# Differential attention with keys on the partitions, the two maps combined by the ratio of their sums

## The diff under test

The scores are computed with keys on the partitions: a slot makes 128 keys of both maps for 512 queries. The exponentials of 8 pairs of key tiles stay in SBUF (14 pair buffers, 2048 columns each). The sums over the keys are made by TensorE, by matmuls with 32 columns of ones on the left, four of them on the four quarters of the array's columns (`tile_position`). When a head's scores are through, the sums go through a matmul with `sel1` and `sel2`, a logarithm and an exponential to give the factor -lambda * (sum of map 1) / (sum of map 2); VectorE multiplies map 2 by it and adds map 1, and TensorE multiplies the result with V, 512 queries at a time. The common factor 1 / (sum of map 1) is left out, since the norm of the head cancels it; `O_E` (eps times the square of the sum) keeps the norm's epsilon in step. A head has 18 slots instead of 16, the weight ring 4 buffers instead of 5, and all weight loads are issued from the SP queue. The transposing DMA, the row sums of ScalarE and the scaling of both maps are gone. Removed lines of the functions above are left out of the diff.

```diff
-O_P = (0, 4096)
-O_A = (8192, 10240, 12288)
-O_AT = (14336, 18432, 22528)
...
-NRING = 5
+NPAIR = 14
+O_P = 0
...
+O_LH, O_L1, O_L2, O_C, O_E = 83456, 84480, 85504, 86528, 87552
+NRING = 4
+O_RING = 88064
...
 LAG = 2
-GATE_AT = 132
-NSLOT = 148
+GATE_AT = 150
+NSLOT = 166
...
+        def MM(out, lhsT, rhs, start, stop, reads, writes, tp=None):
+            if tp is None:
+                P.op("pe", lambda e: e.matmul(out, lhsT=lhsT, rhs=rhs, start=start, stop=stop), reads, writes)
+            else:
+                P.op("pe", lambda e: e.matmul(out, lhsT=lhsT, rhs=rhs, start=start, stop=stop, tile_position=tp), reads, writes)
...
-                wadd((s, qc, "down", i), wb_down[i], 4096, [("wdown", i)], "pool")
+                wadd((s, qc, "down", i), wb_down[i], 4096, [("wdown", i)], "sp")
...
+            DMA("sp", ovb(O_QD[i], 512), q_d[h][:, qc * 512:(qc + 1) * 512], ("qd", i), [("qs", h)], ovc(O_QD[i], 512))
+            DMA("sp", ovb(O_KD[i], 2048), k_d[h], ("kd", i), [("ks", h)], ovc(O_KD[i], 2048))
 
         def load_v(h):
             i = h % 2
             DMA("sp", ovb(O_V[i], 2048), v_d[h].rearrange("p k d -> p (k d)"), ("v", i), [("vs", h // 4)], ovc(O_V[i], 2048))
 
...
+        B_S, B_O = 4, 5
+
+        def slot_item(i):
+            h, u = i // 18, i % 18
+            if u == 4:
+                return ("c", h - 1, 0) if 1 <= h <= 8 else None
+            if u == 5:
+                return ("m", h - 2, 0) if 2 <= h <= 8 else None
+            if h >= 8:
+                return None
+            return ("u", h, u if u < 4 else u - 2)
+
+        def prod(i):
+            it = slot_item(i)
+            if it is None:
+                return
+            kind, h, kt = it
+            sl, bi = i % 2, h % 2
+            if kind == "u":
+                for m in range(2):
+                    rows = slice(64 * m, 64 * m + 64)
+                    MM(bank(2 * sl + m), ov[rows, O_KD[bi] + kt * 128:O_KD[bi] + (kt + 1) * 128], ov[rows, O_QD[bi]:O_QD[bi] + 512], True, True,
+                       ovc(O_KD[bi] + kt * 128, 128) + ovc(O_QD[bi], 512), [bres(2 * sl + m)])
+            elif kind == "c":
+                for m, sel in ((0, sel1), (1, sel2)):
+                    MM(bank(2 * sl + m), sel, ovb(O_LH, 512), True, False, ovc(O_LH, 512) + ["cmat"], [bres(2 * sl + m)])
+                    MM(bank(2 * sl + m), sel, ovb(O_LH + 512, 512), False, True, ovc(O_LH + 512, 512) + ["cmat"], [bres(2 * sl + m)])
+            else:
+                ms_mm(2 * sl)
+
+        def ms_mm(b):
+            MM(bank(b), onesm, ovb(O_SQ, 512), True, False, ovc(O_SQ, 512) + ["cmat"], [bres(b)])
+            MM(bank(b), onesm, ovb(O_E, 512), False, True, ovc(O_E, 512) + ["cmat"], [bres(b)])
+
+        def ms_act(b):
+            ACT(ovf(O_RS, 1024), bank(b), AF.Ln, [bres(b)], ovc(O_RS, 1024))
+            ACT(ovf(O_RS, 1024), ovf(O_RS, 1024), AF.Exp, ovc(O_RS, 1024), ovc(O_RS, 1024), scale=-0.5)
+
+        def plo(gp):
+            return O_P + (gp % NPAIR) * 2048
+
+        def cons(i, gp0):
+            it = slot_item(i)
+            if it is None:
+                return
+            kind, h, kt = it
             sl = i % 2
...
+            if kind == "u":
+                lo = plo(gp0 + 8 * h + kt // 2)
+                u = kt % 2
+                ACT(ovb(lo, 2048).rearrange("p (m u c) -> p m u c", m=2, u=2)[:, :, u, :], pall[:, 2 * sl:2 * sl + 2, :], AF.Exp,
+                    [bres(2 * sl), bres(2 * sl + 1)], ovc(lo + u * 512, 512) + ovc(lo + 1024 + u * 512, 512), scale=0.125)
+            elif kind == "c":
+                ACT(ovf(O_L1, 2048).rearrange("p (m c) -> p m c", m=2), pall[:, 2 * sl:2 * sl + 2, :], AF.Ln,
+                    [bres(2 * sl), bres(2 * sl + 1)], ovc(O_L1, 2048))
+                TT(ovf(O_L2, 1024), ovf(O_L1, 1024), ovf(O_L2, 1024), ALU.subtract, ovc(O_L1, 2048), ovc(O_L2, 1024))
             else:
...
+                ms_act(2 * sl)
+
+        def sums(gp, j):
+            lo = plo(gp)
+            for g in range(4):
+                MM(pall[32 * g:32 * g + 32, B_S, :], ones[:, 0:32], ovb(lo + g * 512, 512), j == 0, j == 7,
+                   ovc(lo + g * 512, 512) + ["cmat"], [bres(B_S)], tp=(0, 32 * g))
+
+        def cstep(step):
+            if step == 0:
+                CP(ovb(O_LH, 512), bank(B_S), [bres(B_S)], ovc(O_LH, 512))
+                TT(ovb(O_LH + 512, 512), bank(B_S), ovb(O_LH, 512), ALU.subtract, [bres(B_S)] + ovc(O_LH, 512), ovc(O_LH + 512, 512))
+            else:
+                ACT(ovf(O_L2, 1024), ovf(O_L2, 1024), AF.Exp, ovc(O_L2, 1024), ovc(O_L2, 1024))
+                TS1(ovb(O_C, 1024).rearrange("p (u c) -> p u c", u=2), ovf(O_L2, 1024).unsqueeze(1).to_broadcast([128, 2, 512]), neglam, ALU.mult,
+                    ovc(O_L2, 1024) + ["neglam"], ovc(O_C, 1024))
+                ACT(ovb(O_E, 512), ovf(O_L1, 1024), AF.Exp, ovc(O_L1, 1024) + ["sm_lneps"], ovc(O_E, 512), bias=lneps, scale=2.0)
+
+        def comb(gp):
+            lo = plo(gp)
+            TT(ovb(lo + 1024, 1024), ovb(lo + 1024, 1024), ovb(O_C, 1024), ALU.mult, ovc(lo + 1024, 1024) + ovc(O_C, 1024), ovc(lo + 1024, 1024))
+            TT(ovb(lo, 1024), ovb(lo, 1024), ovb(lo + 1024, 1024), ALU.add, ovc(lo, 2048), ovc(lo, 1024))
+
+        def pv(h, gp, j):
+            lo = plo(gp)
+            for u in range(2):
+                kt = 2 * j + u
+                MM(bank(B_O), ovb(O_V[h % 2] + kt * 128, 128), ovb(lo + u * 512, 512), kt == 0, kt == 15,
+                   ovc(O_V[h % 2], 2048) + ovc(lo + u * 512, 512), [bres(B_O)])
 
         def fin(h, qc, step):
...
             if step == 0:
...
+                CP(ovf(O_OB, 1024), bank(B_O), [bres(B_O)], ovc(O_OB, 1024))
             elif step == 1:
                 TT(ovb(O_SQ, 512), ovf(O_OB, 1024), ovf(O_OB, 1024), ALU.mult, ovc(O_OB, 1024), ovc(O_SQ, 512), eng="pool")
...
             else:
                 lo = O_OT[qc % 2] + h * 512
                 STT(ovb(lo, 512), ovf(O_OB, 1024), gsub8, ovf(O_RS, 1024), ALU.mult, ALU.mult,
@@ -684,52 +707,58 @@
             for fn in events.pop(cur[0], ()):
                 fn()
 
+        pairs = [0]
+
         def attention(s, qc):
             base = cur[0]
             gp0 = pairs[0]
...
+            pairs[0] += 64
             for h in range(8):
...
+                b = base + 18 * h
                 if h >= 1:
...
+                    at(b + 5, lambda h=h: load_v(h))
                 if h + 1 < 8 and h >= 1:
                     at(b, lambda h=h: load_qk(h + 1, qc))
...
+                at(b + 20, lambda: cstep(0))
+                at(b + 24, lambda: cstep(1))
+                for j in range(8):
+                    gp = gp0 + 8 * h + j
+                    t = b + 25 + ((5 * j) // 4 if h < 7 else j)
+                    at(t, lambda gp=gp: comb(gp))
+                    at(t + 2, lambda h=h, gp=gp, j=j: pv(h, gp, j))
+                if h < 7:
+                    steps = ((0, 37), (1, 38), (2, 42))
+                else:
+                    steps = ((0, 35), (1, 36), (2, 42))
+                    at(b + 40, lambda: (ms_mm(B_O), ms_act(B_O)))
+                for stp, dt in steps:
                     at(b + dt, lambda h=h, stp=stp: fin(h, qc, stp))
...
+            at(base + 128, lambda: DMA("sp", ovb(O_H2T, 4096), h_d[:, qc * 4096:(qc + 1) * 4096], "hc", [("hd",)], ovc(O_H2T, 4096)))
             if qc + 1 < NTC:
...
+                at(base + 127, lambda: load_qk(0, qc + 1))
+                at(base + 146, lambda: load_qk(1, qc + 1))
+                at(base + 147, lambda: load_v(0))
+            prod(0)
+            prod(1)
             credit = 0.0
             for i in range(NSLOT):
...
+                cons(i, gp0)
                 run_events()
                 if i < GATE_AT:
                     if late_list and i % 3 == 0:
                         late_list.pop(0)()
...
+                    if fill[0] is not None and i >= 4:
                         credit = run_fill(credit + fill[1] / max(1, GATE_AT - 1 - i) if i < GATE_AT - 1 else 1e9)
                 else:
                     if i == GATE_AT:
                         assert fill[0] is None and not late_list
                     gate_tile(s, qc, i - GATE_AT)
...
+                if i % 2 == 1:
+                    prod(i + 1)
+                    prod(i + 2)
+                    it = slot_item(i - 3) if i >= 3 else None
+                    if it is not None and it[0] == "u":
+                        sums(gp0 + 8 * it[1] + it[2] // 2, it[2] // 2)
                 wpump()
                 cur[0] += 1
...
+    sel1 = np.zeros((128, 128), np.float32)
+    sel1[:64] = 1.0 / 32
+    sel2 = np.zeros((128, 128), np.float32)
+    sel2[64:] = 1.0 / 32
```

More of the change, by code:

```diff
@@ L145 @@
 CELL = 512
-O_P = (0, 4096)
-O_A = (8192, 10240, 12288)
-O_AT = (14336, 18432, 22528)
[L150 to L162, removed]
-NRING = 5
+NPAIR = 14
+O_P = 0
+O_OB, O_SQ, O_RS = 28672, 29696, 30208
+O_MIX = 31232
+O_X1 = 35328
+O_HB2 = (43520, 44544)
+O_FRC = 43520
+O_RL = 43520
+O_H2T = 45568
```

(82 more changed lines are left out.)

## The program it belongs to

```python
def diff_attention(q, k, v, lam):
    # q, k: (B, 16 maps, S, 64), map = head*2 + component; v: (B, 8 heads, S, 128)
    s = einsum('bhqd,bhkd->bhqk', q, k) * 64 ** -0.5        # blocks of 128 queries
    p = softmax(s, axis=-1).reshape(B, 8, 2, 128, S)
    a = p[:, :, 0] - lam * p[:, :, 1]                       # difference of the two maps
    return einsum('bhqk,bhkd->bhqd', a, v)

def encoder_layer(x, ...):
    h = rmsnorm(x, g_mix)
    q, k, v, f = split(h @ w_in)                            # 1024, 1024, 1024, 512 columns
    q, k = rope(rmsnorm(q, g_q)), rope(rmsnorm(k, g_k))     # per map of 64
    o = rmsnorm(diff_attention(q, k, v, lam), g_sub) * (1 - lambda_init)   # per head of 128
    fr = real(fft2(f)) over tokens and 128 channels of a group
    gates = sigmoid(h @ w_gate + b_gate)
    x = x + (gates[0] * (o @ w_attn_br) + gates[1] * (fr @ w_four_br)) @ w_out
    return x + square(relu(rmsnorm(x, g_mlp) @ w_up)) @ w_down             # 4096 wide
```

## Baseline

| what | value |
|---|---|
| time, median of 3 runs | 5256.84 us (5230.54 to 5429.78) |
| profiled execution, its own time | 5183.8 us |
| its span on the slowest core (core 3) | 5182.3 us |
| spans of the 8 cores | 5095.6 to 5182.3 us |
| TensorE (PE) busy | 4109.7 us, 79% |
| VectorE (DVE) busy | 2652.7 us, 51% |
| ScalarE (ACT) busy | 2566.5 us, 50% |
| GpSimd (POOL) busy | 686.4 us, 13% |
| granted TensorE clock, mean of core 3 | 0.897 of full speed |
| DMA | 884.01 MB, 1,036,625 packets, 816,176 of them under 512 B |

### Its profile

How to read it: one execution, slowest core, us unless ns; L and a number is a source line. 1 busy time by engine, 2 the same in 40 slices (tenths; PEclk the granted TensorE clock), 3 DMA queues, 4 the chain that set the end, 5 groups by cost and what they waited for, 6 DMA issues and landing times.

```text
span 5182.3 us, 58232 instructions; the slowest of 8 cores (5095.6 to 5182.3 us)
## 1 busy us (share of the span) xinstructions
PE 4109.7 (79%) x20700; PEld 1744.6 (34%) x20700; DVE 2652.7 (51%) x5255; ACT 2566.5 (50%) x4754; POOL 686.4 (13%) x861
## 2 busy tenths in 40 slices
PE   5883379788778898788887979699887787868878
PEld 2430133333333442333333333343233333323333
DVE  2363358456365345754646646235663563735632
ACT  2263376455455346554655546335664564645620
POOL 0072000000000036000000000004400000000000
PEclk9996689889889999989898989899988898988999
DMA  9569978979898543997989879853488797996962
GB/s 185 166 137 126 152 184 206 170 187 185 183 165 178 179 152 105 162 181 192 179 212 168 182 186 185 176 179 108 130 174 187 163 195 186 191 179 172 196 172 107
DMA packets 1036625, 884.01 MB, mean 171 GB/s; under 512 B 816176, under 2 KB 927920, under 8 KB 995632
## 3 DMA queue, kind: packets, MB, share of 16 engines
q1 hardware_dynamic: 934560, 486.00, 50.0%
q0 software_dynamic: 101776, 394.29, 28.6%
HBM read 630.61 MB, written 115.34 MB: 144 GB/s over the span
## 4 chain that ended last, share of the span: by engine, by line
PE 43%; DMA 27%; DVE 13%; POOL 7%; ACT 6%; issue 2%; SPq 1%; another core or an unknown queue 0%; DVEq 0%; ACTq 0%; POOLq 0%
PE pall L255 43%; DMA sb_ov<-sb_ov 24%; DVE sb_ov L271 8%; POOL sb_ov L271 7%; ACT sb_ov L268 5%; DVE sb_ov L280 2%; DVE sb_ov L277 1%; DMA wb_vf<-w_in 1%; DMA sb_ov<-x 1%; DMA sb_ov<-dftc 1%; DMA sb_ov<-fr_s 1%; DVE sb_ls L289 1%; SPq L292 0%; ACT sb_sm L268 0%; PE pall L258 0%
## 5 line engine op out<-in xcount | busy, mean ns | idle before, releaser
L255 PE MATMUL pall<-sb_ov 128*128 128x512 bf16 (+2 forms) x19200 | 3950.4, 377 | 960.0 <-DMA sb_ov<-sb_ov 533.7
L255 PEld LDWEIGHTS pall<-sb_ov 128*128 128x128 bf16 (+1 forms) x19200 | 1648.5, 99 | 3161.9 <-issue 692.8
L268 ACT ACTIVATE sb_ov<-pall 128x1024 bf16<-128x1024 f32 (+1 forms) x2040 | 1836.0, 914 | 1762.4 <-PE pall L255 1622.8
L271 DVE TENSOR_TENSOR sb_ov<-sb_ov 128x1024 bf16<-128x1024 bf16 (+3 forms) x1440 | 805.5, 581 | 507.9 <-ACT sb_ov L268 250.0
L271 POOL TENSOR_TENSOR sb_ov<-sb_ov 128x512 f32<-128x512 bf16 (+1 forms) x480 | 455.4, 963 | 1837.9 <-DVE sb_ls L271 808.1
L271 DVE TENSOR_TENSOR sb_ov<-pall,sb_ov 128x512 f32<-128x512 f32 (+1 forms) x624 | 419.3, 683 | 371.8 <-PE pall L255 369.3
L286 DVE COPY sb_ov<-pall 128x512 f32<-128x512 f32 x96 | 65.8, 685 | 612.1 <-PE pall L255 612.0
L280 DVE TENSOR_SCALAR sb_ov<-sb_ov,sb_ls,sb_sm 128x2048 bf16<-128x2048 bf16 x384 | 365.4, 952 | 13.8
L268 ACT ACTIVATE sb_ov<-sb_ov 128x512 f32<-128x512 f32 (+1 forms) x384 | 282.4, 735 | 138.5 <-DVE sb_ov L271 62.7
L268 ACT ACTIVATE sb_ov<-pall,sb_vecs 128x512 f32<-128x512 f32 x192 | 131.8, 687 | 411.5 <-PE pall L255 411.3
L268 ACT ACTIVATION_READ_ACCUMULATOR sb_ov<-pall 128x1 f32 x1536 | 309.3, 201 | 0.0
(11 more groups left out here) (37 smaller groups left out, 654.9 us busy)
## 6 DMA issues: line engine op xcount, KB each, us to landing
sb_ov<-wb_up POOLq DMA_DIRECT2D x96, 1024.0 KB, 8.0
sb_ov<-wb_down POOLq DMA_DIRECT2D x96, 1024.0 KB, 8.0
sb_ov<-k_s SPq DMA_DIRECT2D x192, 256.0 KB, 6.1
sb_ov<-v_s SPq DMA_DIRECT2D x96, 512.0 KB, 5.7
sb_ov<-wb_g POOLq DMA_DIRECT2D x44, 1024.0 KB, 10.7
sb_ov<-wb_af POOLq DMA_DIRECT2D x48, 768.0 KB, 7.1
sb_ov<-x SPq DMA_DIRECT2D x48, 512.0 KB, 5.3
sb_ov<-q_s SPq DMA_DIRECT2D x192, 128.0 KB, 5.5
```

What stands on the lines that cost most here:

```text
L255: P.op("pe", lambda e: e.matmul(out, lhsT=lhsT, rhs=rhs, start=start, stop=stop), reads, writes)
L268: P.op("act", lambda e: e.activation(out=out, in_=in_, func=func, **kw), reads, writes)
L271: P.op(eng, lambda e: e.tensor_tensor(out=out, in0=in0, in1=in1, op=op), reads, writes)
```

## Expected

Bound by one in-order TensorE stream: 5257 - 534 - 240 + 280 + 150 + 100 = 5013 us, less 150 for the clock: 4860 us. Range: half-failed overlap above; clock near full speed without new waits below.

## Measured

Faster: a run takes 9.5% less time than it did.

The kernel became faster by 9.5%: the ratio of its time to the time before is 0.905, with a 95% interval of 0.8995 to 0.9104.

The account below looks back on a forecast made before the run.

Parts of the forecast that it names:

- the wait: TensorE's waits for the transposing DMA, 533.7 us in 60 waits, were to go: -534 us.
- the clock: Granted TensorE clock, averaging 0.897, expected about 0.93 with fewer gaps, some 3.5% off 4,300 us of TensorE work: -150 us.
- V on 512 queries instead of 256: V's multiplication: 1,536 matmuls of 512 columns instead of 3,072 of 256, 619 us becoming 379: -240 us.
- The sums: Sums over the keys on TensorE: 3,072 added matmuls of 512 columns, four at once at an estimated 0.09 us each: +280 us.
- The strongest way to a slower kernel: Sum matmuls run one after another, 759 us instead of 280, clock gains nothing: 5492 us; chance of slower 0.08.
- The five more matmuls a head for the ratio and for epsilon: TensorE, each head: 480 more single matmuls at 0.25 to 0.37 us: +150 us.
- New waits: Waits for the ratio's chain at each head's end and for weights through a ring one buffer shorter: +100 us.

## Looking back

### Why the prediction was right in the time and wrong in its terms

The prediction said 4860 us, 7.5% faster; the measured ratio is 0.905, 9.5% faster. It was right that the transposing DMA was the thing to remove, and its two terms for that, the wait and the clock, came near the measured gain. The terms for the work that the change adds and saves on TensorE were wrong, and it is luck that they cancelled.

**Main cause.** The kernel is faster because the transposing DMA is gone. With only the transposes left out of the kernel before, and every instruction of TensorE, VectorE and ScalarE kept, the time is 0.857 of what it was (span 5182 to 4506 us); the whole change comes to 0.905 (4744 us). By these spans the change gains some 676 us and gives some 238 us back; TensorE's busy time is 321 us above that of the kernel without transposes (4316 against 3995 us). By the ratios the gain is some 750 us and what is given back some 250.

**The transposes were sized by TensorE's wait for them, 534 us, and the clock that rises without the gaps by 150 us.** Together 684 us, near the 676 us that leaving them out took off the profiled span (some 750 by the ratio): 561 us of idle time, and 115 us of busy time for the same matmuls, as the granted clock rose from 0.897 to 0.957. But the wait was a sign of a loaded DMA system, and not by itself the cost: the wait for the down weights went with it (130.1 to 1.4 us), and some 100 us came in other waits. With all 384 transposes made and none of their results read, the kernel still took 0.958 of its time before (5043 us, against 4507 us without transposes): TensorE then waited 552 us for K, V and weights. With q, k and v loaded through ScalarE's queue the waits moved again, to ScalarE and VectorE, and the time stayed (0.953). What runs short, the time of the DMA engines or the one queue that issues the transposes, is not shown apart. The share of the DMA engines' time was 0.79 before and 0.51 without the transposes, so these took, by estimate, about 1,800 us of all 16 engines (0.79 x 5182 - 0.51 x 4506) for 201 MB, near 112 GB/s; the other 683 MB went at near 300 GB/s. Some 160 us of the 1,800 are packets of the weights' queue that took longer (28.6% of 5182 us against 29.3% of 4506); without them it is near 124 GB/s. The Trainium skill, page "DMA: Bandwidth & Descriptors", section "Latency and other measured facts", gives an effective 261 GB/s for a transposing DMA with a non-contiguous middle dimension; these traces, with eight cores at work and other loads between, show less than half of that, and the measurement decides.

**V on 512 queries instead of 256 was booked at -240 us, and it is worth nothing.** With V put back to 256 queries in the changed kernel, the time stayed (0.901 against 0.905 of the time before) and TensorE's busy time rose by 12 us, where the groups' own rows rose by 194. The step that failed was to divide a group's busy time by its count (619.0 us over 3,072). Groups overlap, and one group's row counts time that others count too: the matmul groups before add up to some 4,640 us against 4,110 us of the engine.

**The sums were booked at +280 us and cost about 175.** With 7 of 8 groups of them left out, the median span of a die's four cores fell by 153 us (4734.4 to 4580.9 us), so 8/8 are about 175 us by estimate. Part of their work fills time in which TensorE would wait for exponentials (116.6 us of such waits with all the sums, 163.7 without the seven eighths). The strongest way to a slower kernel, the four matmuls of a group one after another, had the right direction and too high a price: with the sums on the whole array the kernel took 5043 us instead of 4745, still 4% faster than before, where 5492 us was said. By these two numbers, so by estimate, the sums cost 175 us with four at once and 473 us one by one, a factor of 2.7. The Trainium skill, page "TensorE: Matmul & The Clock Gate", section "Measured speedup vs the span model", gives 2.38 for three column tiles of 32; four at once, in this kernel, agree with it in kind.

**The five more matmuls a head for the ratio and for epsilon, +150 us, were not measured alone.** Of the 238 us given back, some 63 us are left beside the sums for them and everything else. That points to a term that was too high, but everything else may hold savings too, so it is not shown. The row of their group rose by 93 us (196.7 to 289.3), and rows overlap.

**New waits, +100 us, hardly came, and an old one went.** TensorE's idle time fell to 428 us, below the 511 us of the kernel before without transposes. The idle time before the matmuls with constant matrices, those of the ratio among them, rose by 33 us (43.8 to 77.2). The wait for the down weights, 130.1 us before, is 2.7 us with a ring of 4 buffers, and with the transposes alone left out, 5 buffers and the old queue it is 1.4 us: it was a cost of the transposes, and neither the ring nor the queue had made it.

**The clock was expected at 0.93, and it came to 0.970.** In steady chunks it went from 0.91 to 0.99, as TensorE's idle time in them fell from 54 to 14 us. The clock moves with the gaps in these runs: 0.97 and over with 428 us idle or less, 0.957 with 511 us, 0.913 with 966 us (the transposes made and not read), 0.897 with 1073 us. What a higher clock gives back was taken as its ratio, 3.5% of the busy time for 3.5% of clock, and here it was less: without the transposes the clock rose by 6.7% and the busy time of the same matmuls fell by 2.8%.

In the profile's own terms, the prediction had -434 us of idle time and +40 us of busy time; it was -644 us and +206 us. Term by term, it had -684 us for the transposes with the clock and +290 us for the rest; it was -676 and +238. The rest is where the luck lies: a saving of 240 us on V that did not exist stood against costs booked some 290 us too high (280 + 150 + 100 us, where the spans leave 238).

### What to carry to other kernels

A wait for a DMA tells who was late, not what was short: before pricing its removal, look at how busy the DMA engines are in that stage, and expect that traffic to delay other loads as well. Do not price a matmul by a group's busy time over its count where groups are pipelined into each other; compare the engine's total, or change the shape and time it. Matmuls with 32 columns on the left can run four at once on the array's columns: sums over the partitions, which this layout of the scores needs, cost an estimated 175 us that way against 473 us on the whole array.

### What the runs showed of the hardware that was not expected

The issue of one SBUF-to-SBUF transposing DMA of 512 KB held the SP queue for 1.4 to 26.2 us (median 3.1), and it landed 4.3 to 39.4 us later. A transposing DMA whose result nobody reads cost this kernel about seven tenths of what one cost that is waited for: 5043 us, against 4507 us without any and some 5260 us with all of them read. Leaving out seven eighths of the sums' matmuls, 276 us by their own row, took 153 us off the time.
